# Expert stage of a routed two-block kernel: the turn of the gathered rows moves from behind gate/up to behind the turn of the activation, for the pair two further on

**Profile.** The page is one execution under the profiler, slowest core; times in us unless marked ns, Lnnn a source line. Parts: engine busy times, 40 slices in busy tenths (PEclk is TensorE's granted clock), DMA queues, the critical chain, the costliest instruction groups (busy, mean ns, idle before and its releaser), DMA issues.

```text
span 1572.2 us, 21346 instructions
## 1 busy us (share of the span) xinstructions
PE 1533.3 (98%) x7614; PEld 1119.2 (71%) x7614; DVE 806.6 (51%) x1492; ACT 613.2 (39%) x1180; POOL 139.9 (9%) x160
## 2 busy tenths in 40 slices
PE   8999999999999999999999999999999999999979
PEld 6787788856788888888888888877887333333347
DVE  4868755687335666665225346764556222222256
ACT  5656633476324545554224323555236100000033
POOL 1015200010000000000000001100001122222110
PEclk9999999999999999999999999999999999999989
DMA  5333243220323333333333322322254999999541
GB/s 209 119 98 101 81 121 98 78 62 28 101 87 95 94 100 93 100 93 99 96 95 100 97 78 67 115 67 75 81 194 160 411 411 410 407 389 380 205 180 54
DMA packets 93570, 232.96 MB, mean 148 GB/s; under 512 B 15664, under 2 KB 16176, under 8 KB 89264
## 3 DMA queue, kind: packets, MB, share of 16 engines
q1 hardware_dynamic: 80032, 209.75, 38.4%
q0 software_dynamic: 13168, 21.87, 4.3%
q10 hardware_dynamic: 288, 0.23, 0.0%
HBM read 282.05 MB, written 16.84 MB: 190 GB/s over the span
## 4 chain that ended last, share of the span: by engine, by line
PE 89%; DVE 6%; ACT 2%; DMA 1%; issue 1%; POOL 0%; ACTq 0%; DVEq 0%; POOLq 0%; SPq 0%
PE ps L350 21%; PE ps L352 21%; PE ps L351 21%; PE ps L1098 11%; PE ps L1117 5%; PE ps L1077 1%; PE ps L486 1%; DVE acc L2175 1%; PE ps L1821 1%; DVE Pb L2417 1%; DVE lo L345 1%; PE ps L1807 1%; PE ps L1689 1%; PE ps L1833 1%; ACT Pb L2064 1%
## 5 line engine op out<-in xcount | busy, mean ns | idle before, releaser
L345 DVE TENSOR_TENSOR lo<-raw,hi 128x512 fp32r<-128x512 f32 x288 | 198.2, 710 | 289.4 <-ACT hi L335 289.2
L335 ACT ACTIVATE hi<-raw 128x512 fp32r<-128x512 f32 x288 | 176.3, 633 | 381.2 <-PE ps L352 380.8
L350 PE MATMUL ps<-HTh,lo 128*128 128x512 f32 x688 | 269.9, 392 | 5.7 <-DVE HTl L442 3.6
L352 PE MATMUL ps<-HTh,hi 128*128 128x512 f32 x688 | 267.9, 389 | 0.0
L351 PE MATMUL ps<-HTl,hi 128*128 128x512 f32 x688 | 267.8, 389 | 0.0
L350 PEld LDWEIGHTS ps<-HTh,lo 128*128 128x128 f32 x688 | 129.1, 188 | 35.6 <-issue 3.6
L352 PEld LDWEIGHTS ps<-HTh,hi 128*128 128x128 f32 x688 | 129.1, 188 | 27.3
L351 PEld LDWEIGHTS ps<-HTl,hi 128*128 128x128 f32 x688 | 129.2, 188 | 26.0
L350 PE MATMUL ps<-hi,HTl 128*128 128x512 f32 (+1 forms) x352 | 137.4, 390 | 0.5 <-ACT zs L1934 0.4
L352 PE MATMUL ps<-hi,HTh 128*128 128x512 f32 (+1 forms) x352 | 133.9, 380 | 0.0
L351 PE MATMUL ps<-lo,HTh 128*128 128x512 f32 (+1 forms) x352 | 133.7, 380 | 0.0
(11 more groups left out here) (400 smaller groups left out, 2524.3 us busy)
## 6 DMA issues: line engine op xcount, KB each, us to landing
raw<-in_wstream SPq DMA_DIRECT2D x384, 256.0 KB, 2.6
slot<-in_wexp SPq DMA_DIRECT2D x64, 1024.0 KB, 18.2
slot<-in_wexp SPq DMA_DIRECT2D x16, 2048.0 KB, 17.4
cum<-cum_d POOLq DMA_DIRECT2D x16, 256.0 KB, 3.7
fcb<-fc_d POOLq DMA_DIRECT2D x16, 256.0 KB, 3.6
YG<-ye_d SPq DMA_DIRECT2D x3, 1024.0 KB, 9.2
X<-in_x SPq DMA_DIRECT2D x4, 512.0 KB, 5.7
xg_d<-xn POOLq DMA_DIRECT2D x4, 512.0 KB, 4.2
```

The source lines that it names most:

```text
L335: act.activation(hi[:, i % RING, :], raw[:, i % RING, :], ACT.Copy).then_inc(hi_ready, 1)
L345: dve.tensor_tensor(lo[:, i % RING, :], raw[:, i % RING, :], hi[:, i % RING, :].bitcast(F32), ALU.subtract).then_inc(lo_ready, 1)
L350: pe.matmul(o, al, bh, start=start, stop=False)
L352: return pe.matmul(o, ah, bh, start=False, stop=stop)
```

**Starting point.**

- runs shown: 1576.67, 1573.78, 1574.09 us
- median: 1574.09 us
- profiled execution, first to last instruction: 1572.2 us
- PE busy: 1533.3 us, 98%
- DVE / ACT / POOL busy: 806.6 / 613.2 / 139.9 us
- mean granted TensorE clock: 0.995 of full
- expert stage, G(0) to the start of D(22): 1215.1 to 1494.5 us

**Reference program.**

```python
hid = jax.nn.silu(jnp.einsum('td,edf->tef', hf, w_gate[sl])) * jnp.einsum('td,edf->tef', hf, w_up[sl])
y = y + jnp.einsum('tef,efd->td', hid * combine[:, sl, None].astype(hid.dtype), w_down[sl])
```

**Change tried.** On PE, T(n + 2) now stands behind t(n), at the end of step n, in place of T(n + 1) behind G(n). G(n) is followed directly by D(n - 1). Step 0, which has no D ahead, does T(1) in its place. On DVE `xt(n + 2)` stands behind the copy to `hT` in the same way.

```diff
@@ PE_MOE
             for n in range(TILES):
                 gate_up(n)
-                if n + 1 < TILES:
-                    turn(n + 1)
                 if n:
                     down(n - 1)
+                else:
+                    turn(1)
                 pe.wait_ge(e_h, n + 1)
                 if n:
                     pe.wait_ge(e_hT, n)
                 for j in range(2):
                     tr = pe.transpose(ps[:, 4, j * P:(j + 1) * P], hid[:, j * P:(j + 1) * P], ident[:, :])
                 tr.then_inc(e_tr, 1)
+                if n + 2 < TILES:
+                    turn(n + 2)
             down(TILES - 1)
@@ DVE_MOE
                 dve.tensor_tensor(hid[:, :], esg[:, :], ps[:, 2 + n % 2, EF:2 * EF], ALU.mult).then_inc(e_h, 1)
-                if n + 1 < TILES:
-                    xt(n + 1)
                 if n:
                     store(n - 1)
+                else:
+                    xt(1)
                 dve.wait_ge(e_tr, n + 1)
                 if n:
                     dve.wait_ge(dn_mm, n * 2)
                 dve.tensor_copy(hT[:, :], ps[:, 4, 0:EF]).then_inc(e_hT, 1)
+                if n + 2 < TILES:
+                    xt(n + 2)
```

**After the run.** New time over old: 1.0042, so close to no change.

| | before | changed |
|---|---|---|
| median of the comparison | 1573.93 us (4 runs) | 1581.76 us (4 runs) |
| second comparison (e5 below) | 1575.38 us (21 runs) | 1582.25 us (5 runs) |
| ratio | | 1.0042, interval 1.0031 to 1.0054; second 1.0048, 1.0035 to 1.0062 |
| span of the profile | 1572.2 us | 1580.4 us |
| G(0) to the start of D(23) | 284.12 us | 290.15 us |

The changed kernel is slower by 0.4 to 0.5%. The forecast was 1579 us, slower, in a range of 1571 to 1586.

The account below looks back on a forecast made before the run. PE was taken to bound the expert stage, transfers close behind. Terms -6.4 + 0.6 + 11 = +5.2 us took the span from 1572.2 to 1577.4, and the median from 1574.1 to 1579.3, rounded 1579 us; range 1571 to 1586.

Parts of the forecast that it names:

- The bound: Expert stage: PE is the bound, busy 279.7 of 280 us, with transfers close behind at a DMA share of 0.94.
- Gain: Steps of the expert stage: fewer tile-shape changes save 3.1 us at G beside D and 3.3 at T beside t.
- The second term: T beside t: t loses its fixed 0.15 us in 22 steps, 3.3 us; ends 0 and 3.3.
- rival D: T beside t: t keeps its fixed part, so that gain is nothing; 1582.6 us, chance 0.10.
- First step: Step 0: T(2), now ahead of G(1), waits for both halves of xt(1); cost 0.6 us besides T(2) itself.
- Hidden work: Expert stage: SiLU, hid, xt(n + 2) and SP's weight stream stay hidden beside PE's work, at no cost.
- Late gathers: T waits for gathers: per three-step cycle overflow pair 1.3, behind fetches 0.4, ordinary 0; six cycles 10.2, gather(6) 1, total 11 us.
- stretched room: POOL's gathers: a wait of w at T(n + 2) adds w to the next gather's room from issue to use.
- The ordinary class: Gathers neither for overflow pairs nor behind fetches: landing taken as 8.9 us against 8.9 us of room, wait 0.
- The rule for a transfer from GpSimd: Gathers: 2.0 us plus bytes over 436 GB/s, 3.2 us for 512 KB, so none late and that term 0.
- rival B: Gathers land in time, so only gain and first step count: faster, 1568.3 us, chance 0.14.
- Rival E: Expert stage: waits drop PE's clock to half, ten waits giving 17 us more: 1596 us, chance 0.06.

Follow-up runs that it names:

- e5: The changed kernel again, unaltered, for more runs and a second profile: 1582.25 us.
- e1: The changed kernel with POOL issuing gather(n + 3) ahead of scatter(n - 1) and the overflow fetches: 1569.58 us, ratio 0.997.
- e9: The kernel with gathers issued ahead of scatter and fetches, T(n + 2) moved between G(n) and D(n - 1), four borders a step: 1575.94 us, ratio 1.0008.
- e6: The kernel with gathers issued ahead, T(n + 2) split: half inside G(n), half behind it, six borders a step: 1587.37 us, ratio 1.0086.
- e12: The changed kernel again, unaltered, for a third profile: 1580.33 us.
- e2: The changed kernel with gather(n + 3) issued behind scatter(n - 1) but ahead of the two overflow fetches: 1578.15 us, ratio 1.0025.
- e4: The kernel before with T(n + 1) moved behind D(n - 1) on PE, nothing else changed: 1573.23 us, ratio 0.9994.
- e7: The changed kernel without the overflow fetches and PE's wait for them: 1577.15 us, ratio 1.0024.

**Why the prediction was right, point by point.**

- **The bound** held: PE bounds the stage, and its waits were the place where time went. The forecast of 1579.3 missed the measured 1581.8 by 2.5 us, most of it ahead of the stage.
- **Gain, 6.4 us:** from e1's stage with its 10.30 us in step 0, 21 steps give 21 x 0.30 = 6.3 us, and step 22 another 0.15. G took 6.92 and D 3.53, as forecast; t took 0.28 for 0.22 and T 0.96 for 1.03, the same in sum. The working called the G and D border "two changes of shape less, 0.14 us" and set T beside t down as a gain of its own. A step has two borders less in all, two in place of four: 0.14 is what they cost in the times of G and D, 0.16 what they cost in those of t and T (1.40 to 1.24), and the pair is worth 0.30 (e9 and e6). The second term was taken at the upper of its two ends without a row for it, and that end came true; rival D falls.
- **First step, 0.6 us:** step 0 is 1.68 longer, and T itself, which costs 1.03 wherever it stands, is in it. 0.65 is left.
- **Hidden work** stayed hidden: no wait for hid, for xt beyond step 0, or for weights. The DMA share was 0.93 in place of 0.94; in e1, where no gather is late, it was 0.96 at 378 GB/s, with 0.96 and 381 forecast for such steps.
- **Late gathers, 11 us:** measured 11.9. The room of 8.9 us can be read off directly: T(4) starts 8.96 us behind its gather's issue without a wait. Its parts did not come out as forecast, and that they sum to nearly the same is in part luck. The overflow pairs cost 4.8 us where 7.8 stood, the pairs behind the fetches 5.2 (gather(6) among them) for 3.4, and the ordinary pairs 1.8 for nothing. Gather(5) cost 2.1 us, but T(17) and T(20) did not wait at all, and then the gathers behind them had no stretched room: T(18) and T(21) came 1.9 and 1.5 us late, with 0.4 forecast. T(9) shows that rule as it was meant: its landing of 8.8 us met a room of 6.3 that the 1.1 us of T(8) had stretched to 7.4, and it came 1.4 us late. The ordinary class was taken too short. The forecast wanted no wait there behind a late pair, and T(13), T(16) and T(22) came 0.7, 0.5 and 0.7 us late; gather(13) took 9.7 us, where 8.9 was taken:

```profile
1362.01 1.09 PE L1077 MATMUL ps<-ident,XE 128*128 128x128 f32 x8 [0.48 <-DMA XE<-xg_d,sidx]
```

  In e5 and e12 the three parts are 4.0, 6.3 and 1.9 and 4.0, 6.7 and 1.4 us.
- **The rule for a transfer from GpSimd** (the Trainium skill, "DMA: Bandwidth & Descriptors", Anatomy of one DMA, 3.2 us by estimate) would have made it 1568 us. The trace disagreed, and rival B fell with it: landings of 7.1 to 11.0 us in mid-stage. The time B gives is what e1 reaches when room replaces speed.
- **Rival E, the clock,** did not act in the stage of the changed kernel: behind its longest wait, 1.89 us, the clock stayed at 1.00, as this row shows (compare e2's for the same stretch):

```profile
1264.00:1268.00 4.00, 3.95 (x22) 1.92 (x24) 1.29 (x2) 0.00 (x0) 3.36 (x4) 1.00 1.00 411
```

  It was closer than the 0.06 I gave it: in e2 a wait of 1.83 us cost 1.7 us of clock.
- **No term stood for** the late start and the dip at 142 us. The sum for the stage was 5.2 us and 6.0 measured; the rest of the 7.8 us between the medians lies ahead of it.

**What to carry to other kernels.**

When a consumer is moved earlier, follow its data back to the queue that issues it: count what stands ahead in that queue and what each of those entries waits for, and compare the room from issue to use with the landing times in the trace, even if nobody waits for them now. Here moving the issue cost nothing: a gather issued ahead of the scatter and the fetches turned +0.4% into -0.3%. Work on tiles of one shape should be neighbours; here every pair of borders between 128*64 and 128*128 cost 0.30 us, while in e4 only 0.1 of the 0.3 us was left, since G then waited for a copy.

**What the runs showed of the hardware that I had not expected.**

- An indexed fetch of which every index is out of bounds, so that no weights move, still costs POOL the time of its issue (1.0 us, and 0.3 us until the next one) and its queue small packets: without these 16 fetches (e7) POOL's queue has 10864 packets in place of 13168, both times for 21.9 MB, and the waits fell by 4 us.
- Two waits of like length had opposite effects on the clock, 1.89 us (stayed at 1.00) and 1.83 us (fell to half for part of 4 us). Behind 3.33 us it fell as well.
- The same program can lose 1.5 to 3 us to such a dip in a place that no edit touched, here at 142 us. Reading one stage from start to start (284.12 us in three profiles of before, 290.15, 290.48 and 290.44 in three of the changed kernel) was far sharper than the medians.
